# Folded norms, hand-loaded function tables, DVE transposes and 64-column products in a hybrid decoder layer

### What is the reference?

```python
def l2norm(t):
    return t * lax.rsqrt(jnp.sum(t * t, axis=-1, keepdims=True) + 1e-6)

q = l2norm(q) * GDN_HEAD_K ** -0.5
k = l2norm(k)
beta = jax.nn.sigmoid(b_logit)
gc = jnp.cumsum(g, axis=-1)                 # log decays, by chunk
dec = exp(gc_t - gc_s) for t >= s
a_mat = jnp.where(strict, beta * (k @ k.T) * dec, 0.0)
rhs = jnp.concatenate([k * (beta * jnp.exp(gc)), v * beta], axis=-1)
w, u = split(triangular_solve(a_mat, rhs, lower=True, unit_diagonal=True))
qk = (q @ k.T) * dec
# scan over chunks
v_new = u - w @ state
o = (q * jnp.exp(gc)) @ state + qk @ v_new
state = jnp.exp(glast) * state + (k * jnp.exp(glast - gc)).T @ v_new
# then, for each head
y = o * lax.rsqrt(jnp.mean(o * o, axis=-1, keepdims=True) + 1e-6) * w_norm * silu(z)
```

### What was edited?

Five things. The norms of q and k are no longer applied: q's factor cancels in the last norm (its epsilon is scaled with it, the squares of q are added to those of o), and k's factor goes into per-token columns (KN), computed from the transposed k (KT) with a Square and a reduction. The strict lower A and its transposes by TensorE are not made; only its transpose is, directly from KK. The transpose of X is made by VectorE in 32x32 blocks up to level 4, and by TensorE only at the last. The products that yield a 64-block (HGRN2's first level, P and Y of the last level of the inverse) take 64 columns and 64-wide weights. ScalarE's function tables are loaded by hand, and combine's Newton step moves from VectorE to ScalarE.

```diff
@@ PE
                             for c in range(CPG):
-                                m = ck(H[f"m{l % 2}"], g * CPG + c)
-                                last = mm(ck(out, c), m, m, start=True, stop=True)
+                                m, o = ck(H[f"m{l % 2}"], g * CPG + c), ck(out, c)
+                                if ATT_LEVELS[l] == 64:
+                                    if c == 0:
+                                        t.hold()
+                                    last = mm(o[0:64, 64:P], m[:, 0:64], m[:, 64:P], start=True, stop=True)
+                                else:
+                                    last = mm(o, m, m, start=True, stop=True)
...
                             if l == 0:
-                                t.wait("xy", g + 1)
                                 t.wait("at", g + 1)
+                                t.wait("yt", g + 1)
...
-                                last = mm(ck(out, c % CPG), ck(AT_, c), ck(X_, c), start=True, stop=True)
+                                if l == 5:
+                                    if c % CPG == 0:
+                                        t.hold()
+                                    last = mm(ck(out, c % CPG)[64:P, 0:64], ck(AT_, c)[0:64, 64:P], ck(X_, c)[0:64, 0:64],
+                                              start=True, stop=True)
+                                else:
+                                    last = mm(ck(out, c % CPG), ck(AT_, c), ck(X_, c), start=True, stop=True)
                             t.done(last, "pP")
-                            if l == 0 and g == 1:
-                                turned("KT", "kdec", conv["k"], groups=[1])
-                            for i in range(NG if l and g == 0 else 0):
+                            for i in range(NG if l == 5 and g == 0 else 0):
...
-                            if l:
-                                t.wait("XT", 2 * (l - 1) + g + 1)
+                            if l == 5:
+                                t.wait("XT", g + 1)
+                            else:
+                                t.wait("yt", 2 * l + g + 1)
...
-                                    last = mm(ck(out, c % CPG), ck(PP, c), ck(Y_, c), start=True, stop=True)
+                                    if c % CPG == 0:
+                                        t.hold()
+                                    last = mm(ck(out, c % CPG)[0:64, 64:P], ck(PP, c)[64:P, 0:64], ck(Y_, c)[64:P, 64:P],
+                                              start=True, stop=True)
...
-                    for m, (n_, g) in enumerate((("k", 0), ("k", 1), ("q", 0), ("q", 1))):
-                        t.wait("sqc", (3 if n_ == "k" else 1) + g)
-                        out = job(("N", m), "lnc", m + 1)
-                        t.done(mm(out[:], ones, gs(tmp[n_], g), start=True, stop=True), "pN")
+                    t.wait("c2", 2)
+                    turned("KT", "kdec", conv["k"])
                     project(6, "Gv", 1, "rawv")
-                    t.wait("nrm", 2)
-                    products("KK", "A", conv["k"], conv["k"])
-                    t.wait("nrm", 4)
+                    products("KK", "at", conv["k"], conv["k"])
                     products("QK", "qkd", conv["k"], conv["q"])
-                    turned("AT", "at", A_, need="A")
-                    turned("KT", "kdec", conv["k"], groups=[0])
@@ DVE
                     split(7)
-                    for m in range(4):
-                        t.wait("rc", m + 1)
-                        b, g = conv["kq"[m // 2]], m % 2
-                        t.done(V.tensor_tensor(gs(b, g), gs(b, g), gs(tmp["kq"[m // 2]], g), ALU.mult), "nrm")
+                    for g in range(NG):
+                        t.done(V.tensor_copy(c4(gs(Y_, g)), over_chunks(ident)), "eye")
+                    for g in range(NG):
+                        t.wait("ksq", g + 1)
+                        t.done(V.tensor_reduce(KN[:, K_SS, g * CPG:(g + 1) * CPG], c4(gs(KSQ, g)), AX.X, ALU.add), "kss")
...
+                    for g in range(NG):
+                        t.wait("pKT", g + 1)
+                        kt = c4(bank_at[("KT", g)][:])
+                        t.done(V.tensor_tensor(c4(gs(RK, g)), kt, per_chunk(GC[:, KEG], g), ALU.mult), "rk")
+                        t.done(V.tensor_tensor(c4(gs(KDEC, g)), kt, per_chunk(GC[:, KKD], g), ALU.mult), "kdec")
+                    t.wait("kw", 4)
                     for g in range(NG):
                         t.wait("pKK", g + 1)
                         t.wait("dec", g + 1)
                         for c in range(CPG * g, CPG * (g + 1)):
-                            last = V.scalar_tensor_tensor(ck(A_, c), ck(bank_at[("KK", g)], c % CPG), GC[:, KB, c:c + 1],
-                                                          ck(DEC, c), ALU.mult, ALU.mult)
-                        t.done(last, "A")
+                            last = V.scalar_tensor_tensor(ck(AT_, c), ck(bank_at[("KK", g)], c % CPG), KN[:, K_NW, c:c + 1],
+                                                          ck(DECT, c), ALU.mult, ALU.mult)
+                        t.done(last, "at")
...
                         t.done(merge(V, Y_, g, 0, True, half_data(gs(AT_, g), 1, True)), "xy")
+                        t.wait("xy", g + 1)
+                        t.done(V.transpose(gs(X_, g), gs(Y_, g)), "yt")
...
                                 t.done(merge(V, X_, g, l + 1, False, half_data(bank_at[("X", l, g)][:], h, False)), "X")
+                                if l < 4:
+                                    t.wait("X", 2 * l + g + 1)
+                                    t.done(V.transpose(gs(Y_, g), gs(X_, g)), "yt")
...
+                            t.wait("sqg", 1)
+                            t.done(V.tensor_tensor(gs(QSQ, 0), gs(QSQ, 0), gs(OSQ, 0), ALU.add), "osum")
@@ ACT
                 n = N.engine(act, half)
+                use(LN_EXP)
...
+                    use(LN_EXP)
...
-                    norms = [("k", 0), ("k", 1), ("q", 0), ("q", 1)]
...
+                    for g in range(NG):
+                        t.wait("pKT", g + 1)
+                        t.done(A(gs(KSQ, g), bank_at[("KT", g)][:], ACT.Square), "ksq")
...
-                    for g in range(NG):
-                        copies(g, "at", gs(AT_, g), bank_at[("AT", g)][:], need="pAT")
...
-                        t.done(A(VN[:, c % 2, :], bank_at[("VN", c)][:, 0:P], ACT.Copy), "vn")
+                        t.done(A(VN[:, c % 2, :], bank_at[("VN", c)][:, 0:P], ACT.Copy, scale=KN[:, K_W, c:c + 1]), "vn")
@@ combine, DVE
-                V.tensor_scalar(y(3), y(0), 1.0 / D, EPS, ALU.mult, ALU.add)
-                V.tensor_tensor(y(4), y(2), y(2), ALU.mult).then_inc(E["nt"], 1)
...
                 dve.wait_ge(E["nt"], 4 * t + 4)
-                V.scalar_tensor_tensor(ht[i][:], ht[i][:], y(7), wn[:], ALU.mult, ALU.mult).then_inc(E["o"], 1)
+                V.scalar_tensor_tensor(ht[i][:], ht[i][:], st[:, t, 7:8], wn[:], ALU.mult, ALU.mult).then_inc(E["o"], 1)
@@ combine, ACT
+            nc.scalar.preload_act_table_set(LN_EXP)
...
+                A(y(4), y(2), ACT.Square).then_inc(E["nt"], 1)
+                act.wait_ge(E["nt"], 4 * t + 1)
+                A(y(5), y(4), ACT.Copy, scale=y(3)).then_inc(E["nt"], 1)
+                act.wait_ge(E["nt"], 4 * t + 2)
+                A(y(6), y(5), ACT.Identity, scale=-0.5, bias=eps[:, COL_1P5:COL_1P5 + 1]).then_inc(E["nt"], 1)
+                act.wait_ge(E["nt"], 4 * t + 3)
+                A(y(7), y(6), ACT.Copy, scale=y(2)).then_inc(E["nt"], 1)
```

More of the change, by code:

```diff
@@ L27 @@
 AX = mybir.AxisListType
+LN_EXP, TANH_EXP = "natural_log_exp_and_others", "exp_and_others"
 P = 128
@@ L56 @@
 C_COL = C_SCAN + HALF
-COL_EPS, COL_EPS4, COL_LNHQ, COL_LNGQ = range(4)
-C_TRUNK = C_COL + 4
+COL_EPS, COL_EPS4, COL_LNHQ, COL_GO, COL_HALF, COL_1P5 = range(6)
+C_TRUNK = C_COL + 6
 C_US = C_TRUNK
@@ L86, in constant_tables @@
     c[:, C_COL + COL_LNHQ] = math.log(0.5 * P ** -0.5)
-    c[:, C_COL + COL_LNGQ] = math.log(P ** -0.5)
+    c[:, C_COL + COL_1P5] = 1.5
+    c[:, C_COL + COL_GO] = 4 * P * EPS * EPS
+    c[:, C_COL + COL_HALF] = math.log(0.5)
     c[:, C_TOK:C_TOK + NT] = i[:, None] + P * np.arange(NT)[None, :]
@@ L103, in psum_banks @@
     level = lambda l: [(("A", l, g), None) for g in range(NG)]
-    solve = lambda l: [(("P", l, 0), None)] + [(("XT", l - 1, g), None) for g in range(NG if l else 0)] + \
+    solve = lambda l: [(("P", l, 0), None)] + [(("XT", g), None) for g in range(NG if l == 5 else 0)] + \
         [(("P", l, 1), None)] + [(("X" if l < 5 else "Y", l, g), None) for g in range(NG)]
@@ L108, in psum_banks @@
     jobs += [(("OH", g), 6 + g) for g in range(NG)] + [(("Gv", 0), None)]
[L109 to L112, removed]
+    jobs += pair("NH", "KT") + [(("Gv", 1), 7)] + pair("KK")
+    jobs += [(("QK", g), 6 + g) for g in range(NG)]
+    for l in range(5):
         jobs += solve(l)
@@ L197, in trunk @@
         EGR, GB = G["egr"][:, 0:HALF], tmp["v"]
+        QSQ, OSQ = tmp["q"], tmp["k"]
```

(87 more changed lines are left out.)

63 lines of the change are left out of this document (22 added, 41 removed).

### What does the profiler show before the change?

One profiled execution on the slowest core, in us unless ns is written; L12 is line 12 of the kernel. 1 busy time (PEld: TensorE's weight loads), 2 busy tenths in 40 slices (PEclk: granted clock), 3 DMA queues, 4 the chain that ended last, 5 costly groups with the idle time before them and its releaser, 6 DMA issues. The chain is left out here.

```text
span 2495.1 us, 38417 instructions
## 1 busy us (share of the span) xinstructions
PE 2222.5 (89%) x11930; PEld 1812.5 (73%) x11930; DVE 1489.8 (60%) x2567; ACT 1268.8 (51%) x1954; POOL 393.0 (16%) x380
## 2 busy tenths in 40 slices
PE   5999999999979999999999599983999999999940
PEld 3887887888857888878888578873777776666720
DVE  5554645536555536555455356666777776666748
ACT  5464444543654543645436344441666655555648
POOL 0211102002102002120020000001334322222300
PEclk9999999999989999999999899986999999999975
DMA  2101101011021011011010243424999999999968
GB/s 106 43 18 44 35 25 43 26 35 42 10 94 35 26 35 40 20 43 34 18 51 18 101 164 135 148 104 165 369 364 362 354 366 356 355 360 351 342 237 334
DMA packets 96412, 362.33 MB, mean 145 GB/s; under 512 B 18480, under 2 KB 34992, under 8 KB 71728
## 3 DMA queue, kind: packets, MB, share of 16 engines
q1 hardware_dynamic: 68656, 293.58, 32.5%
q0 software_dynamic: 20736, 41.99, 4.3%
q10 hardware_dynamic: 6912, 25.17, 2.5%
HBM read 327.11 MB, written 67.11 MB: 158 GB/s over the span
## 5 line engine op out<-in xcount | busy, mean ns | idle before, releaser
L896 PE MATMUL ps<-hT_hi,W_hi 128*128 128x512 f32 x1024 | 420.2, 410 | 15.4 <-issue 15.4
L898 PE MATMUL ps<-hT_hi,W_lo 128*128 128x512 f32 x1024 | 403.7, 394 | 2.2 <-issue 2.2
L897 PE MATMUL ps<-hT_lo,W_hi 128*128 128x512 f32 x1024 | 402.6, 393 | 0.0
L1739 DVE TENSOR_TENSOR e_w_lo<-e_wgu,e_w_hi 128x1024 fp32r<-128x1024 f32 x192 | 229.4, 1222 | 144.8 <-ACT e_w_hi L1685 138.7
L1685 ACT ACTIVATE e_w_hi<-e_wgu 128x1024 fp32r<-128x1024 f32 x192 | 196.7, 1055 | 194.4 <-DMA e_wgu<-in_w_up 133.2
L896 PEld LDWEIGHTS ps<-hT_hi,W_hi 128*128 128x128 f32 x1024 | 195.2, 191 | 56.3 <-issue 22.2
L1802 PE MATMUL e_gu<-e_w_hi,e_x_hi 128*128 128x512 f32 x512 | 227.3, 444 | 8.6 <-DVE e_x_lo L1746 8.6
L898 PEld LDWEIGHTS ps<-hT_hi,W_lo 128*128 128x128 f32 x1024 | 194.3, 190 | 46.1 <-issue 4.9
L897 PEld LDWEIGHTS ps<-hT_lo,W_hi 128*128 128x128 f32 x1024 | 195.1, 190 | 36.0 <-issue 1.9
L1804 PE MATMUL e_gu<-e_w_hi,e_x_lo 128*128 128x512 f32 x512 | 202.0, 395 | 0.0
L1803 PE MATMUL e_gu<-e_w_lo,e_x_hi 128*128 128x512 f32 x512 | 200.9, 392 | 0.0
(11 more groups left out here) (366 smaller groups left out, 4549.1 us busy)
## 6 DMA issues: line engine op xcount, KB each, us to landing
e_wgu<-in_w_gate SPq DMA_DIRECT2D x48, 1024.0 KB, 9.2
e_wgu<-in_w_up SPq DMA_DIRECT2D x48, 1024.0 KB, 21.2
e_wd<-in_w_down SPq DMA_DIRECT2D x48, 1024.0 KB, 15.9
W<-in_w_proj SPq DMA_DIRECT2D x65, 512.0 KB, 3.6
k_wgu<-in_w_gate SPq DMA_DIRECT2D x16, 1024.0 KB, 8.9
k_wgu<-in_w_up SPq DMA_DIRECT2D x16, 1024.0 KB, 20.8
k_wd<-in_w_down SPq DMA_DIRECT2D x16, 1024.0 KB, 15.6
c_y<-tmp_y SPq DMA_DIRECT2D x16, 1024.0 KB, 11.9
```

The costliest lines, as they stand in the source:

```text
L896: mm(out, l_hi, r_hi, start=(k == 0), stop=False)
L897: mm(out, l_hi, r_lo, start=False, stop=False)
L898: return mm(out, l_lo, r_hi, start=False, stop=(k == KD - 1))
L1739: V.tensor_tensor(by_gate(part_of(w_lo, q)), raw_part(i, q), by_gate(part_of(w_hi, q)).bitcast(F32), ALU.subtract).then_inc(E["wlo"], 1)
```

### How long did it take before?

| | |
|---|---|
| profiled execution | 2496.72 us |
| its span | 2495.1 us |
| TensorE matmul busy | 2222.5 us (89%) |
| TensorE weight load busy | 1812.5 us (73%) |
| VectorE busy | 1489.8 us (60%) |
| ScalarE busy | 1268.8 us (51%) |
| GpSimd busy | 393.0 us (16%) |
| mean granted TensorE clock | 0.953 |
| transposes of A (L988, all heads) | 8.5 us busy |
| Y products of the last level (L1023) | 16.1 us busy, x128 |
| one convolution tap on VectorE (L731) | 1.281 us |
| one column-scaled product on VectorE (L818), 128x128 | 0.346 us |
| first merge of a group (L253 from SBUF) | 0.762 us |
| one table load of ScalarE | 1.28 us |
| one tile of combine | 4.55 us (L1876 starts at 2449.94, then at 2454.49) |
| in it, passes of VectorE over 1024 columns | 3 of 1.28 us |
| DMA share, 2430 to 2495 us | 0.83, at 338 GB/s |

### What happened to the run time?

Change in run time: -3.3%.

The changed kernel took 2416.23 us (median of 4 runs, 2412.79 to 2418.17) against 2497.32 us for the kernel before (median of 4 runs). The ratio is 0.9674, 95% interval 0.9657 to 0.9690: 81 us less. The profiled execution has a span of 2416.5 us against 2495.1 us, 78.6 us less.

The account below looks back on a forecast made before the run. The prediction took TensorE to set the pace in the trunk and summed 2497.5 - 104 (off TensorE) + 40 (back through VectorE) - 10 (outside) = 2424 us, 8 times in 10 between 2394 and 2456 us.

Parts of the forecast that it names:

- 104 us removed from TensorE: Heads: norm products and transposes 70.5 us, half-size products 24 us, waits of weight loads 10 us, together about 104 us.
- What leaves TensorE there counts: Trunk: TensorE sets the pace (busy 185.3 of 190.0 us), so work removed from it counts, less the cover it gave.
- It loses 70.5 us: Heads: norm products 28.8 us, four fifths of the transposes of X 33.2 us, transposes of A 8.5 us leave TensorE.
- 10 us of the waits ahead of their weight loads: Norm products in the heads: their weight loads waited 15.4 us for issue, of which 10 us was counted as saved.
- If half the columns halve them, 24 us more: Half-size products (HGRN2's first level, P and Y of the last level): 48.3 us of TensorE time, halved, saving 24 us.
- 3 us a head ahead of the first level, and 2 us over the levels: 40 us back: Inverse in each head: TensorE waits for VectorE's scaling, merges and transposes, giving back 40 us in all.
- The estimate of VectorE's chain, 3.7 to 4.5 us: One level of the inverse: two merges, two transposes (0.7 to 1.1 us each) and a convolution tap, plus signals.
- The bad case that the forecast named: Every level waits about 2.5 us more: 40 levels cost 100 us, first level's start 24; 2508 us; slower given 0.03.
- The first norms give 6 us, combine 4 and the router nothing: Outside the heads: table loads at first norms and gates some 6 us, last stage 4 us, router nothing as TensorE is full.
- the forecast's reason: Last stage (combine): its transfers are dense (share 0.83), so 4 us was counted for the stage, not 11.

### Why was the prediction right, and which of its steps were not?

The forecast was 2424 us (2394 to 2456); the kernel took 2416.23 us against 2497.32 us before, ratio 0.9674. The time was right because misses in several of its terms cancelled: it counted 104 us removed from TensorE, 40 us given back to VectorE and 10 us won outside the heads; measured were about 60 to 63 (25 + 20 + 8 + 7 us by the parts below; or the 54.2 us by which the eight heads became shorter, plus 9.1 us of new waits: 3.0 in the inverse and 6.1 ahead of the last norm), about 13 given back (the 9.1 us, and 3.5 that the 8 already hold) and about 24 outside (3.9 + 6.6 + 5.6 + 9.9 us, less 1.6 in and before the experts). So the mechanism was right in its main step, and that the sum came within 8 us was luck.

**The main cause.** TensorE sets the pace of the heads, and the change takes instructions out of its stream and puts few waits in their place (12.6 us over the eight heads). The eight heads give 54.2 of the 78.6 us that the profiled execution is shorter. Doing parts of that work again shows it: four more 128x512 products a head, as many as the change removed, cost 25 us, the transposes of X made by TensorE in levels 1 to 4 again cost 20 us, full-size instead of 64-column products 8 us (each to some 7 us); the transposes of A, 8.5 us of TensorE's busy time before and about 7 us by their pace (0.109 us each), are the one part that no run put back, so their worth is an estimate. By the level, which the trace shows to a hundredth: 4.51 us before, 3.70 us after, 4.50 us with the transposes back. The second cause is the function tables: loaded by hand in the kernel before, with nothing else changed, they gave ratio 0.9912, 22 us, all of it outside the heads.

**"What leaves TensorE there counts".** Right, and the step on which the forecast stands.

**"It loses 70.5 us" of norm products and transposes, and 10 us of the waits ahead of their weight loads.** The mechanism was right, the size too large: for the norm products and the transposes of X, 28.8 + 10 + 33.2 = 72 us were counted and 25 + 20 us came back when that work was restored. Busy time overstates a short group: eight transposes show 1.04 us busy but the next group starts 0.87 us after them, since the modelled ends overlap; 256 of them are 28 us, not 33. The waits ahead of the weight loads (0.2 us each) lay behind running matmuls and were worth nothing visible. Part of what is left may have been the clock: the kernels with the transposes and with the products restored were at half clock for 6.8 and 10.2 us less (of 41.0 us), which is worth up to 3 and 5 us of time; the four runs of each bear out only the second.

**"If half the columns halve them, 24 us more".** Mis-sized by a factor of about three: 8 us (9.6 by the spans). Eight small products (64 columns) take 0.60 us where full ones take 0.89, so a third goes, not a half; every change between 64-wide and full products adds 0.10 to 0.15 us; and the shorter products no longer cover ScalarE's copy of P, the level's first product, for which Y, its second, waits 0.44 us a head, 3.5 us in all. The Trainium skill, "TensorEngine Tiling (Array Packing)", section Tiling Modes, says that switching the mode drains the engine; the traces agree with 0.10 to 0.15 us a switch.

**"3 us a head ahead of the first level, and 2 us over the levels: 40 us back".** This step failed. The wait ahead of the first level is 0.20 + 1.44 us a head in the changed kernel, but it was 1.22 us before as well: a chain of scaling, copying and merging was there already, so only 0.4 us a head are new. Over the levels there is next to nothing: 1.4 us in all, ahead of the second level, where 1.8 us stood before. Together that is 3.0 us over eight heads and not 40. The estimate of VectorE's chain, 3.7 to 4.5 us, was too high: it measured 3.40 us, with the transpose at 0.71 us and only 0.64 us from its start to the next merge's. That is 0.30 us inside TensorE's 3.70 us. How thin that margin is, one run shows: with one more transpose for each, 1.28 us a level, the level took 4.50 us and the kernel 2441.83 us. The bad case that the forecast named, 2.5 us of new wait a level, would have taken some 2.8 us more of VectorE's work in each. Waits that it did not name are the last norm's product, 6.1 us, which now needs the sum of two squares, and the 3.5 us of Y.

**"The first norms give 6 us, combine 4 and the router nothing".** All three were too small. The starts gave 3.9 us in the first half and 6.6 in the second, 10.5 us, and 10.0 of that come with the tables alone; combine gave 5.6 us. In combine the forecast's reason held: VectorE's wait for its input rose from 13.3 us in one wait to 22.0 us in seven, so the transfers took over, and moving the Newton step to ScalarE is worth 1.4 us at most (94.9 us before, 90.7 with the tables alone, 89.3 with both). The router gave 9.9 us where nothing was expected, and 9.1 come with the tables alone. TensorE was indeed full in its steady part (139.1 of 140.0 us before, 140.0 after), but the stage has ends: 25.1 to 22.2 us from the last head to its first product, 233.7 to 231.1 us to the last output product, and 19.0 to 14.6 us from there to the last router product, where each tile's norm stands alone on the path.

A table load costs what the rows gave, 1.28 us: with automatic loads in combine it starts at 2424.28 us and its function at 2425.57. The Trainium skill, "ScalarE: Activation LUTs", section Table sets: the hidden batching unit, says that a log and an exp share one set; automatic loading put one load ahead of each of them (16 and 16 in combine), and the hand-written load of the common set made it one in all.

### What carries over to other kernels?

When one engine is full, take the value of removed instructions from the distance between group starts and not from busy time, and then look in the row before: a wait that seems to be created may have stood there already. Before moving work to another engine, compare that engine's chain with the full engine's time for the same step; here 3.40 against 3.70 us made the move free, and 1.28 us more of such work cost 0.80 us of every level. A steady part that is full says nothing of a stage's ends, and a half-size product pays only where products of its shape stand together and nothing waits for their result.

### What did the runs show of the hardware that was not expected?

- Products on different quarters of the array interleave. In the last level the first Y products (rows 64 to 127) start at 333.05 us between P products (rows 0 to 63) that go on to 333.14 us: six starts in 0.16 us, 0.01 to 0.05 us apart, where the products of one kind follow each other every 0.06 us.
- The granted clock differs between kernels of nearly the same work. Between 50 us and the end of the heads TensorE was at half clock (1.2 GHz) for 44.4 us before, 41.0 in the changed kernel, 34.1 with the transposes back and 30.7 with four more products a head, but 41.0 again with full-size products and 44.4 with one more transpose for each on VectorE. About half of it lies in and around the norm between the two halves, where TensorE waits for VectorE, and the rest in short stretches elsewhere. Each figure is from one execution, and only with four more products a head do all four runs show a higher mean clock (0.957 against 0.954 to 0.956). Why the number of the short stretches differs was not tried.
- Table loads cost far more where the same engine also does the small steps of a norm: the same two automatic loads a tile cost 4.2 us of the stage in the kernel before and 27.5 us in the changed kernel.
